# Grouping v by two heads and 512 tokens in place of one head and 1024, with the first loads in another order

**Profiler page.** The page is one execution under the profiler, slowest core; times in us unless marked ns, Lnnn a source line. Parts: engine busy times, 40 slices in busy tenths (PEclk is TensorE's granted clock), DMA queues, the critical chain, the costliest instruction groups (busy, mean ns, idle before and its releaser), DMA issues.

```text
span 2736.1 us, 36700 instructions; the slowest of 8 cores (2710.8 to 2736.1 us)
## 1 busy us (share of the span) xinstructions
PE 2513.0 (92%) x12580; PEld 1228.5 (45%) x12580; DVE 1697.9 (62%) x2742; ACT 504.8 (18%) x794; POOL 344.3 (13%) x290
## 2 busy tenths in 40 slices
PE   5899899999999999999999999999778977987996
PEld 4788544444444444444444444444323433433443
DVE  2577676666666676676666744444358756772854
ACT  1111233333211211112112122222100000000211
POOL 3011122222000000000000000000013212220333
PEclk8999999999999999999999999999889998998998
DMA  9745554453321322313213245544687798778651
GB/s 150 130 94 105 126 131 122 126 129 113 71 63 31 74 50 55 69 36 70 62 33 72 54 128 139 139 123 125 190 248 176 178 252 226 186 182 201 254 196 77
DMA packets 101077, 341.13 MB, mean 125 GB/s; under 512 B 6560, under 2 KB 59936, under 8 KB 68384
## 3 DMA queue, kind: packets, MB, share of 16 engines
q0 software_dynamic: 32336, 125.85, 28.4%
q1 hardware_dynamic: 68560, 212.95, 22.5%
HBM read 359.74 MB, written 104.86 MB: 170 GB/s over the span
## 4 chain that ended last, share of the span: by engine, by line
PE 71%; DMA 14%; DVE 8%; issue 3%; POOL 2%; ACT 1%; SPq 1%; another core or an unknown queue 0%; DVEq 0%; POOLq 0%; ACTq 0%
PE ps L270 57%; PE ps L395 7%; PE ps L285 5%; DMA arena<-y_s 3%; DMA arena<-g_s 3%; DMA mg_s<-arena 2%; POOL arena L840 2%; DMA arena<-w_v 1%; DMA arena<-xtok 1%; DMA g_s<-arena 1%; DMA mx_s<-arena 1%; PE ps L306 1%; DMA arena<-w_o 1%; DVE arena L588 1%; DVE arena L613 1%
## 5 line engine op out<-in xcount | busy, mean ns | idle before, releaser
L270 PE MATMUL ps<-arena 128*128 128x512 bf16 x8960 | 2001.1, 386 | 142.3 <-DVE arena L530 88.1
L270 PEld LDWEIGHTS ps<-arena 128*128 128x128 bf16 x8960 | 882.0, 99 | 1252.7 <-issue 245.2
L285 PE MATMUL ps<-arena 128*128 128x256 bf16 x2048 | 236.4, 279 | 28.2 <-DMA arena<-xT 15.6
L395 PE MATMUL ps<-arena 128*128 128x512 bf16 x1024 | 226.5, 385 | 18.8 <-DVE arena L753 14.8
L405 ACT ACTIVATE arena<-ps 128x512 f32<-128x512 f32 x160 | 95.2, 595 | 747.1 <-PE ps L270 733.9
L285 PEld LDWEIGHTS ps<-arena 128*128 128x128 bf16 x2048 | 204.2, 100 | 58.4 <-issue 30.9
L530 DVE TENSOR_TENSOR arena<-ps,arena 128x512 f32<-128x512 f32 x160 | 109.7, 685 | 152.4 <-PE ps L270 152.4
L776 POOL DMA_DIRECT2D arena<-w_q x64 | 34.5, 539 | 1236.5 <-PE ps L270 1236.5
L536 DVE TENSOR_TENSOR ps<-arena,ps 128x512 f32<-128x512 f32 x160 | 111.4, 696 | 106.3 <-PE ps L270 95.5
L533 DVE TENSOR_TENSOR arena<-arena,ps 128x512 f32<-128x512 f32 x160 | 110.0, 688 | 97.7 <-PE ps L270 84.2
L550 DVE TENSOR_TENSOR ps<-arena,ps 128x512 f32<-128x512 f32 x160 | 111.1, 695 | 92.5 <-PE ps L270 92.4
(11 more groups left out here) (65 smaller groups left out, 1327.0 us busy)
## 6 DMA issues: line engine op xcount, KB each, us to landing
arena<-w_q POOLq DMA_DIRECT2D x64, 1024.0 KB, 9.1
g_s<-arena SPq DMA_DIRECT2D x32, 1024.0 KB, 8.2
arena<-w_o POOLq DMA_DIRECT2D x32, 1024.0 KB, 11.0
arena<-g_s SPq DMA_DIRECT2D x32, 1024.0 KB, 19.7
y_s<-arena SPq DMA_DIRECT2D x32, 896.0 KB, 6.4
arena<-y_s SPq DMA_DIRECT2D x28, 1024.0 KB, 33.6
mx_s<-arena SPq DMA_DIRECT2D x64, 256.0 KB, 4.8
arena<-mx_s SPq DMA_DIRECT2D x16, 1024.0 KB, 7.5
```

The costliest lines, as they stand in the source:

```text
L270: m = e.matmul(out, lhs[:, k, :], rhs[:, k, :], start=(k == 0 and not more), stop=(k == 7), skip_group_check=more)
L285: m = e.matmul(ps[:, n % 4, 0:256], xk[:, k // 2, (c % 4) * 128:(c % 4 + 1) * 128], wv[:, k, :], start=(k == 0), stop=(k == KC - 1))
L395: m = e.matmul(ps[:, dg % 8, :], MGS[tb % 2][:, k, (c % 4) * 128:(c % 4 + 1) * 128], WO[n][:, k, :], start=(k == 0), stop=(k == KC - 1))
```

**Old kernel.**

| what | value |
|---|---|
| three timed runs | 3063.88, 2723.7, 3100.98 us |
| profiled execution: time / span of its slowest core | 2737.87 / 2736.1 us |
| spans of the 8 cores | 2710.8 to 2736.1 us |
| granted TensorE clock, mean of a core | 0.957 to 0.966 |
| busy TensorE / VectorE / ScalarE / GpSimd | 92% / 62% / 18% / 13% |
| matmuls of the v stage (L285) | 236.4 us busy, x2048 |
| matmuls of the quads (L270) | 2001.1 us busy, x8960 |

**Computes.**

```python
p = jnp.einsum('bsd,dc->bsc', x, w_in[l])
ua, va, za, xb, cb, bb, zb, ga, gb = jnp.split(p, splits, axis=-1)
ya = chunked_sgu(ua, va, ln_v_g[l], ln_v_b[l], w_s[l], b_s[l]) * jax.nn.silu(za)

def chunked_sgu(u, v, ln_g, ln_b, w_s, b_s):      # 8 heads of 256 columns, chunks of 128 positions
    u = jax.nn.gelu(u).reshape(bsz, nc, CHUNK, A_HEADS, A_HEAD_DIM)
    v = jax.nn.gelu(v).reshape(bsz, nc, CHUNK, A_HEADS, A_HEAD_DIM)
    v = layer_norm(v, ln_g.reshape(A_HEADS, A_HEAD_DIM), ln_b.reshape(A_HEADS, A_HEAD_DIM))
    w = jnp.where(causal[None], w_s, jnp.zeros_like(w_s))
    mixed = jnp.einsum('hts,bcshd->bcthd', w, v)
    mixed = mixed + jnp.transpose(b_s)[None, None, :, :, None]
    return (u * mixed).reshape(bsz, s, A_WIDTH)
```

**Modification.** A group becomes two heads by 512 tokens, still 8 items: group g has heads 2(g//4) and 2(g//4)+1 and the 512 tokens g%4. Group 0 takes its items in the order of two 256-token pieces, each for both heads; the others take four items of the first head, then four of the second. Groups 0 to 3 thus need a new quarter of x each. A slab's buffer comes free after the 4th (even head) or 8th (odd head) item of the head's last group. The first loads are issued as slab 0, x piece 0, slab 1, x piece 1, then the other pieces, in place of x 0, slab 0, x 1, x 2, x 3, slab 1, the others. The two small set-up matmuls on TensorE come after group 0, and the set-up of CC and WSB on VectorE after the normalization of group 0. The stores of the mixed values go to the same scratch tensor.

```diff
--- before.py
+++ after.py
@@ -65,10 +65,18 @@
 
 
 
-def vg(g): return 2 * (g // 4) + g % 2, (g // 2) % 2
-
-
-V_LAST = {h: max(g for g in range(16) if vg(g)[0] == h) for h in range(8)}
+V_ITEMS = [[(0, 0), (0, 1), (1, 0), (1, 1), (0, 2), (0, 3), (1, 2), (1, 3)]] + [[divmod(i, 4) for i in range(8)]] * 15
+
+
+def v_head(g, hh): return 2 * (g // 4) + hh
+
+
+
+def v_done(h): return 8 * (4 * (h // 2) + 3) + (8 if h % 2 else 4)
+
+
+
+def mx_tiles(h, tp): return [4 * (4 * (h // 2) + 2 * tp + t) + 2 * (h % 2) + dh for t in range(2) for dh in range(2)]
 
 
 LOAD_AT = {w: LAST_Q[w - 3] + 1 if w - 3 >= NV else 0 for w in range(NV + 2, NSLAB)}
@@ -271,32 +279,34 @@
             m.then_inc(s_q, 1)
 
         def v_group(g):
-            h, tp = vg(g)
-            raw(h)
-            wv = RAW[h % 3].rearrange("p (k c) -> p k c", k=KC)
-            for c in range(8):
-                n = 8 * g + c
-                if g in (0, 2) and c % 2 == 0:
-                    e.wait_ge(s_x[tp * 4 + c // 2], 32)
+            tp, t = divmod(g % 4, 2)
+            for i, (hh, c) in enumerate(V_ITEMS[g]):
+                n = 8 * g + i
+                h = v_head(g, hh)
+                wv = RAW[h % 3].rearrange("p (k c) -> p k c", k=KC)
+                if c == 0:
+                    raw(h)
+                if g < 4 and hh == 0 and c % 2 == 0:
+                    e.wait_ge(s_x[2 * g + c // 2], 32)
                 if n >= 4:
                     e.wait_ge(s_gv, n - 3)
                 for k in range(KC):
-                    xk = xplain(tp, k % 2, c // 4).rearrange("p (k t) -> p k t", k=8)
-                    m = e.matmul(ps[:, n % 4, 0:256], xk[:, k // 2, (c % 4) * 128:(c % 4 + 1) * 128], wv[:, k, :],
+                    xk = xplain(tp, k % 2, t).rearrange("p (k t) -> p k t", k=8)
+                    m = e.matmul(ps[:, n % 4, 0:256], xk[:, k // 2, c * 128:(c + 1) * 128], wv[:, k, :],
                                  start=(k == 0), stop=(k == KC - 1))
                 m.then_inc(s_v, 1)
 
         def mix(g):
-            h, tp = vg(g)
             for i in range(4):
-                dh, t = divmod(i, 2)
-                e.wait_ge(s_dv, dv_vh(g, t * 4 + 3))
+                hh, dh = divmod(i, 2)
+                h = v_head(g, hh)
+                e.wait_ge(s_dv, dv_vh(g, V_ITEMS[g].index((hh, 3))))
                 if g > 0:
                     e.wait_ge(s_mx, 4 * (g - 1) + i + 1)
                 else:
                     e.wait_ge(s_set, 18)
                 for c4 in range(4):
-                    m = e.matmul(ps[:, 4 + i, c4 * 128:(c4 + 1) * 128], VH[(g % 2) * 8 + t * 4 + c4][:, dh * 128:(dh + 1) * 128],
+                    m = e.matmul(ps[:, 4 + i, c4 * 128:(c4 + 1) * 128], VH[(g % 2) * 8 + hh * 4 + c4][:, dh * 128:(dh + 1) * 128],
                                  WSB[:, h, :], start=True, stop=True)
                 m.then_inc(s_mp, 1)
 
@@ -369,14 +379,14 @@
                 e.wait_ge(s_yb[s][6], ysrc)
             product(b11(q), SUMS[w % 2][:, 4], XR[s][6])
 
+        v_group(0)
         e.wait_ge(s_tri, 1)
         e.wait_ge(s_ones, 1)
         for half in range(2):
             e.matmul(ps[:, 4 + half, :], S_ONE, S_WSF2[:, half * 512:(half + 1) * 512], start=True, stop=True).then_inc(s_setp, 1)
-        for g in range(16):
+        for g in range(1, 16):
             v_group(g)
-            if g > 0:
-                mix(g - 1)
+            mix(g - 1)
         quad(0)
         mix(15)
         for q in range(1, NQ):
@@ -550,10 +560,9 @@
             e.tensor_tensor(out=b11(q), in0=GB[q % 2], in1=b11(q), op=ALU.add).then_inc(s_st, 1)
 
         def mix_out(g):
-            h, tp = vg(g)
             for i in range(4):
                 n = 4 * g + i
-                dc = 2 * h + i // 2
+                dc = 2 * v_head(g, i // 2) + i % 2
                 e.wait_ge(s_mp, n + 1)
                 if n >= 3:
                     e.wait_ge(s_mxs[n % 3], 16 * (n // 3))
@@ -594,16 +603,6 @@
         e.memset(S_ONE, 1.0).then_inc(s_ones, 1)
         e.memset(NHALF, -0.5)
         e.memset(EPS_AP, LN_EPS).then_inc(s_set, 1)
-        e.wait_ge(s_tri, 1)
-        e.tensor_copy(out=WSB, in_=S_WSF).then_inc(s_set, 1)
-        e.wait_ge(s_pp, 16)
-        e.wait_ge(s_bsd, 16)
-        e.wait_ge(s_setp, 2)
-        for dc in range(16):
-            h = dc // 2
-            e.scalar_tensor_tensor(out=CC[:, dc, :], in0=ps[:, 4 + h // 4, (h % 4) * 128:(h % 4 + 1) * 128], scalar=pp_lnvb(dc),
-                                   in1=S_BS[:, h, :], op0=ALU.mult, op1=ALU.add).then_inc(s_set, 1)
-        e.wait_ge(s_set, 18)
         for g in range(16):
             MV, RS, VE = mv_of(g), rs_of(g), ve_of(g)
             for c in range(8):
@@ -620,9 +619,20 @@
             e.wait_ge(s_rs, g + 1)
             if g >= 2:
                 e.wait_ge(s_mp, 4 * (g - 1))
-            for c in range(8):
-                e.tensor_scalar(out=VH[(g % 2) * 8 + c], in0=GV[(8 * g + c) % 12], scalar1=MV[:, c, 0:1], scalar2=RS[:, c:c + 1],
+            for c, (hh, c4) in enumerate(V_ITEMS[g]):
+                e.tensor_scalar(out=VH[(g % 2) * 8 + hh * 4 + c4], in0=GV[(8 * g + c) % 12], scalar1=MV[:, c, 0:1], scalar2=RS[:, c:c + 1],
                                 op0=ALU.subtract, op1=ALU.mult).then_inc(s_dv, 1)
+            if g == 0:
+                e.wait_ge(s_tri, 1)
+                e.tensor_copy(out=WSB, in_=S_WSF).then_inc(s_set, 1)
+                e.wait_ge(s_pp, 16)
+                e.wait_ge(s_bsd, 16)
+                e.wait_ge(s_setp, 2)
+                for dc in range(16):
+                    h = dc // 2
+                    e.scalar_tensor_tensor(out=CC[:, dc, :], in0=ps[:, 4 + h // 4, (h % 4) * 128:(h % 4 + 1) * 128], scalar=pp_lnvb(dc),
+                                           in1=S_BS[:, h, :], op0=ALU.mult, op1=ALU.add).then_inc(s_set, 1)
+                e.wait_ge(s_set, 18)
             if 3 <= g <= 12:
                 xsum((g - 3) // 5, 2 + (g - 3) % 5)
             if g == 14:
@@ -790,15 +800,15 @@
                         e.wait_ge(s_q, 7 * (LAST_Q[w - 3] + 1))
                     load_slab(w)
 
+        load_slab(0)
         load_x(0, 0, 0)
-        load_slab(0)
+        load_slab(1)
+        load_x(0, 0, 1)
         e.wait_ge(s_wsd, 16)
         e.affine_select(out=S_WSF, in_=S_WSF, pattern=[[0, 8], [1, 128]], compare_op=ALU.is_ge, fill=0.0, base=0,
                         channel_multiplier=-1).then_inc(s_tri, 1)
-        load_x(0, 0, 1)
         load_x(0, 1, 0)
         load_x(0, 1, 1)
-        load_slab(1)
         load_x(1, 0, 0)
         load_x(1, 0, 1)
         load_x(1, 1, 0)
@@ -807,8 +817,8 @@
         e.dma_start(out=XHALO, in_=xh_d.rearrange("p (k t) -> p k t", k=KC)).then_inc(s_xh, 16)
         for g in range(16):
             for w in range(3, NV + 2):
-                if V_LAST[w - 3] + 1 == g:
-                    e.wait_ge(s_v, 8 * g)
+                if (v_done(w - 3) - 1) // 8 == g:
+                    e.wait_ge(s_v, v_done(w - 3))
                     load_slab(w)
             e.wait_ge(s_dv, dv_ve(g))
             e.tensor_tensor(out=rs_of(g), in0=ve_of(g), in1=NHALF[:, 0:8], op=ALU.pow).then_inc(s_rs, 1)
@@ -854,17 +864,16 @@
         e.dma_start(out=S_BS, in_=bass.AP(bs_t, 0, [[0, 128], [128, 8], [1, 128]])).then_inc(s_bsd, 16)
 
         def store_mx(g):
-            h, tp = vg(g)
+            tp, t = divmod(g % 4, 2)
             for i in range(4):
                 n = 4 * g + i
                 e.wait_ge(s_mx, n + 1)
-                e.dma_start(out=mx_d[y_uz(h, tp)][:, i, :], in_=MX[n % 3]).then_inc(s_mxs[n % 3], 16)
+                e.dma_start(out=mx_d[y_uz(v_head(g, i // 2), tp)][:, 2 * (i % 2) + t, :], in_=MX[n % 3]).then_inc(s_mxs[n % 3], 16)
 
         def load_mx(n):
             h, tp = divmod(n, 2)
-            g = 4 * (h // 2) + 2 * tp + h % 2
-            for i in range(1, 4):
-                e.wait_ge(s_mxs[(4 * g + i) % 3], 16 * ((4 * g + i) // 3 + 1))
+            for i in mx_tiles(h, tp):
+                e.wait_ge(s_mxs[i % 3], 16 * (i // 3 + 1))
             if n > 0:
                 e.wait_ge(s_um, 4 * n)
             else:
```

**Estimate beforehand.** Loads were taken to bound the first 100 us: 8 to 11 us gained by group 3's end, against 2 to 5 us for slab 3, net 3 to 10 us of some 2730. Forecast 2722 us, range 2702 to 2744.

**Outcome.** Change in run time: +0.28%.

The changed kernel took 2731.08 us (median of 19 runs) against 2724.18 us before (19 runs); the ratio is 1.0028, 95% interval 1.0019 to 1.0037. It is slower by about 7.6 us.

What follows compares the result with a forecast made beforehand.

Steps and rivals of the forecast that it cites:

- The loads set the pace of the first 100 us: First 100 us: six items left after the last x piece, group 3 ends at 95 to 98 us, 8 to 11 gained.
- The same bytes go ahead of the last piece of x: Front loads: the last piece of x should land at about the same 84 us as before.
- slab 3 may come late: Slab 3, issued just behind the last x and slab 2, may cost 2 to 5 us against the gain.
- The moved set-up on VectorE and TensorE: Set-up moved on VectorE was to fall into stretches where VectorE is 40% busy; no cost in us given.
- The way named to the other side: Every late slab stalls TensorE about 5 us and drops its clock; three eat the gain and more, 2745 us; no own chance.

**Why the prediction was wrong.**

**The main cause.** The change lost time because it moved one kind of load, a slab of weights, to just ahead of the stores of the mixed values. In GpSimd's program the slab that takes the buffer of an odd head was issued behind GpSimd's root of the group (about 2 us after VectorE started on the group's mixed values). It is now issued ahead of the root, 7 us behind another slab and between 1 and 9 us ahead of VectorE's mixed values (3.8 us on core 0 near 165 us). With the groups, the front and the order of the first loads left as they were and only the slabs issued at the new items, the kernel took 1.0034 (1.0012 to 1.0055) of the time before, the same as the whole change (1.0028). With the whole change kept and only that one slab put back behind the root, it took 0.9977 (0.9958 to 0.9995). The sign of the result hangs on it. The other slab of each pair moved too, by four items; with that one alone moved in the kernel before, the time was 1.0014 (0.9991 to 1.0038) and no store wait grew over 5.2 us.

**How it costs time.** VectorE writes the mixed values of a group as four tiles into a ring of three buffers, so the fourth tile waits until the store of the first has landed. The changed kernel on core 0, VectorE:

```profile
165.35 2.07 DVE L569 SCALAR_TENSOR_TENSOR arena<-ps,arena 128x512 f32<-128x512 f32 x3
174.96 0.75 DVE L569 SCALAR_TENSOR_TENSOR arena<-ps,arena 128x512 f32<-128x512 f32 x1 [7.55 <-DMA mx_s<-arena]
```

and busy time by window of the same core (last three: granted clock, DMA share, GB/s):

```profile
160.00:168.00 8.00, 8.00 (x83) 7.25 (x82) 6.21 (x20) 1.53 (x4) 2.19 (x2) 1.00 1.00 156
168.00:176.00 8.00, 7.84 (x72) 6.79 (x70) 1.04 (x3) 0.38 (x1) 0.00 (x0) 1.00 0.79 160
176.00:184.00 8.00, 6.08 (x62) 5.44 (x63) 7.47 (x20) 2.12 (x6) 0.00 (x0) 1.00 0.09 35
```

The DMA engines are full while both slabs are under way; VectorE does 1.04 us of work in 8 us, and behind it TensorE, waiting for normalized tiles, falls to 6.08 us of 8. The slabs are issued by GpSimd and the stores by SyncE. The Trainium skill, "DMA: Bandwidth & Descriptors", section "Issuing engines are not separate DMA queues", says that transfers started by different engines run on the same 16 DMA engines and interleave; the trace agrees, with the store wait at 7.55 us here and 1.85 us when the second slab stood behind the stores.

**Why a few such waits are not absorbed.** The fourth tiles of the changed kernel on core 0:

```profile
111.39 0.75 DVE L569 SCALAR_TENSOR_TENSOR arena<-ps,arena 128x512 f32<-128x512 f32 x1 [7.77 <-DMA mx_s<-arena]
...
125.54 0.75 DVE L569 SCALAR_TENSOR_TENSOR arena<-ps,arena 128x512 f32<-128x512 f32 x1 [1.23 <-DMA mx_s<-arena]
```

A group with a short store wait takes VectorE 125.54 - 111.39 = 14.15 us, and TensorE 14.87 us (from mix to mix before, 89.06 to 103.93). VectorE, once behind, makes up only 0.7 us per group. TensorE runs one group ahead, which hides some lag, but a wait of 7.6 us in place of 1.2 takes 6.4 / 0.72, nine groups, to recover, and one comes every four groups, near 111, 175 and 235 us. TensorE's stalls for normalized tiles between 90 and 290 us on core 0:

```profile
PE ps L309 <- DVE arena L623: 6.8, 6, 1.9
```

There were none on this core in the kernel before, nor with the slab put back. To the stalls comes what they do to the clock. Behind the stalls that ended at 113.69 and 114.98 us, and behind none:

```profile
115.44 15.80 PE L295 MATMUL ps<-arena 128*128 128x256 bf16 x128
...
131.97 14.14 PE L295 MATMUL ps<-arena 128*128 128x256 bf16 x128
```

The granted clock was 0.91 over 113 to 131 us, and the group took 1.66 us more. The same 15.80 us and 0.91 followed the stall near 240 us, but not the one near 177 us (14.13 us, 1.00). Together that makes 6.8 + 3.3 = 10.1 us on this core.

As the mean of the eight cores TensorE was not busy for 7.8 us of the 180 us from 105 to 285 us. In the kernel before it was 1.5 us, in that kernel with only the slabs issued at the new items 4.8 us, and in the changed kernel with the slab back behind the root 0.4 us.

**Point by point.**

- The loads set the pace of the first 100 us, and with six items left behind the last piece of x in place of ten, 8 to 11 us are gained there: right in mechanism, too large by 3 to 6 us. On core 0 TensorE waited for the last x until 85.26 us and then had 96 matmuls, six items, of group 3 left, for 12.06 us. Group 3 ended 5.3 us sooner (99.8 in place of 105.1 us, means of eight cores). With the stores of the mixed values left out of both kernels the changed one ended it 8.4 us sooner and kept that to the end of the v stage, and its time relative to the kernel before was 0.9924 against 0.9952. That this is the size forecast is a coincidence: the changed kernel without stores wasn't waiting for the last x at all.
- The same bytes go ahead of the last piece of x, so it lands at about the same time: wrong by some 3 us. TensorE's last wait for x ended at 87.6 us in place of 84.7 us (means of eight cores), and these 3 us are missing from the gain. That the extra group of stores, which now falls under the loads of x, is what delays it fits the runs (without stores the kernel before had its last x at 79.7 us), but was not isolated.
- Against the gain, slab 3 may come late and stall TensorE by 2 to 5 us: this is the step that failed. It priced only TensorE's wait for a slab, and took the rest of the kernel as untouched. Between 90 and 290 us those waits were nearly absent (1.0 us on one core, 1.9 us on another, none on six). The cost of a slab load was what it did to the stores beside it, and through VectorE's ring to TensorE; from group 3 to the end of the v stage (VectorE's operation g21 on the first quad) that cost some 11 us, so that this point, which should have come sooner, came 5.4 us later (307.9 against 302.5 us, means of eight cores). The chain of waits of the kernel before already had stretches of store, tile and normalization between 150 and 310 us, but the sum stopped at 105 us.
- The moved set-up on VectorE and TensorE costs nothing that shows: the changed kernel without stores has all of it and still is the faster one.
- The way named to the other side, three late slabs that stall TensorE by 5 us each and end at 2745 us, had the right place (slabs, after 100 us) and the wrong wait: TensorE stalled for normalized tiles, not for slabs. That stalls lower the clock was right (15.80 in place of 14.14 us for a group, twice on core 0). 2745 us was too much. The time of 2731.08 us lies in the range, the direction was wrong.

Does it take both slabs, or is one enough? Putting the slab behind the root changes its order and its distance to the other one. The run of the changed kernel with the two slabs 22 us apart (0.9992, interval 0.9964 to 1.0021) separates them in part. There a slab without another one under way, issued 1.4 to 2.9 us ahead of VectorE's mixed values, made them wait 6.3 to 7.7 us; 3.7 to 5.3 us ahead it was 3.2 to 4.4 us, and 5.5 to 6.8 us ahead 1.8 to 4.2 us. With another slab issued 7 us before it, as in the change, 3.6 to 4.5 us ahead still meant 6.2 to 8.2 us. So one slab just ahead of the stores is enough for the long wait, and the pair seems to widen the stretch in which it happens. These are sorted after the fact from single executions; no run varied the distance alone.

**What to carry to other kernels.**

When a change regroups work, list every transfer whose issue point moves with it and ask what small latency-bound store or load is in flight at that moment; here the cost of a big load was paid by its neighbour, not by its reader. Where one engine's loop is only slightly shorter than the critical engine's (14.15 against 14.87 us here), a single long wait isn't absorbed in the next iterations but carried for many; look at that margin before calling a stage bound by the other engine. And a prefetch is better issued behind the short stores of its stage than just ahead of them, if it still arrives in time; that one move was worth 1.0028 against 0.9977 here.

**What the runs showed of the hardware that was not expected.**

A slab load (1024 KB as written) landed 9 to 12 us after its issue when no other was under way (8.6 to 10.8 us near 115 us in the run with the slabs 22 us apart, 11.6 us near 152 us in the kernel before), and two of them 7 us apart, with the stores, kept the DMA engines nearly full for about 20 us (shares of 1.00 and 0.79 in the two windows above, at 156 and 160 GB/s). A 256 KB store issued in that stretch held its buffer for about 9 us (the wait of 7.55 us and the 1.4 us of the two tiles before it), against 2.6 us in quiet stretches (1.2 and 1.4 us). What counted was where the load stood to the store: one slab alone made the wait 7.65 us when issued 1.4 us ahead of VectorE's tiles and 3.97 us when issued 4.6 us ahead; issued 1.8 us after VectorE had started on them, it left 1.85 us (there with another slab 13 us before it). Moving one load by about 5.6 us relative to four such stores, three times in a kernel of 2.7 ms, was worth 0.5% of the time (1.0028, interval 1.0019 to 1.0037, against 0.9977, interval 0.9958 to 0.9995).
